# An encoder layer on one core: gates without GpSimd, first-stage loads and squares reordered, v's turns dealt out unevenly

## Chip, cores and metric

One core of a Trainium2 chip. The metric is the device time of one execution in microseconds (us); it was run three times, and a further execution was taken by the profiler.

## What is computed

One layer of a bidirectional encoder, 2048 tokens of 1024 channels, float32. Cut to the parts that the change touches:

```python
h = rms_norm(x, g_mix)                      # x * rsqrt(mean(x*x) + eps) * g
proj = h @ w_in                             # columns: RWKV part, then q, k, v of the attention
# RWKV-7 time mixing, 8 heads x 64 channels, two directions d
w_raw = w0[d] + tanh(xw) @ w2[d]
decay = exp(-exp(-softplus(-w_raw) - 0.5))
iclr = sigmoid(a0[d] + xa @ a2[d])
kk = heads(k * k_k)
kk = kk * rsqrt(sum(kk * kk) + 1e-12)
kd = k * (1 + (iclr - 1) * k_a)
b = iclr * kk
# scan over tokens, state S of 64 x 64 for each head and direction
S = S * w + (S @ -kk) b^T + v k^T ;  y = S @ r
x = x + concat(y_rwkv, y_attention) @ w_out
x = x + conv_glu(rms_norm(x, g_ffn))
```

## The kernel before

All tensors lie with channels on the 128 partitions. Each phase is a block in which every engine has an instruction stream of its own, and semaphores (`done(engine, name, n)`: wait until `name` has counted to n) order the streams. Phases follow one another behind a barrier of all engines: first stage, banded attention, RWKV projection, gates, recurrence, output projection (mix), up and down projection. A matrix product in two-part precision is three matmuls (lines 91 to 93): high by high, high by low, low by high.

**First stage** (`first_block`, lines 125 to 447). Four quarters of 512 tokens (n) by six weight tiles (m: four of q heads, one of k, one of v), 24 items g = 6n + m. For every quarter x comes in eight tiles of 128 channels into one buffer `xt` (line 185); ScalarE (ACT) squares them into two slots of `sq` (296), VectorE (DVE) adds them up in `total` (405), TensorE (PE) sums over partitions (239), ACT takes the root (301), DVE the reciprocal (`invert`, 394), GpSimd (POOL) scales x (`scale`, 373), ACT writes the high part h_hi (307) and DVE the low part h_lo (411). The next quarter's work is spread over this quarter's items: loads at m = 0, squares and additions of four tiles each at m = 1 and m = 2, PE's sum at the end of m = 2, the root there, the reciprocal at m = 3, scaling from m = 3 to 5, high and low parts at m = 4 and 5. `load_x` for tile k waits for the low part of the same tile of the quarter before, since it overwrites `xt`. Beside this every item needs its weights: `load_w(g + 3)` on SyncE's queue (SP) waits until w_lo of item g + 1 is written (188), ACT casts w_hi (313), POOL subtracts for w_lo (377), PE multiplies. Each q or k item is then squared (342), summed per head (246), rooted (319), inverted (419) and scaled (424, `normed`), and q is saved (212). In SP's stream `load_w(g + 3)` stands ahead of `load_x`.

**Gates** (`gates_block`, lines 833 to 1064). Four quarters n by eight items (two directions d by four units of 128 channels), 32 items g. PE multiplies for the decay (`p_tok`, 950) and for iclr (`p_iclr`, 953), forms the running sum over a chunk from the item before (`p_csum`, 941), and once per quarter the sum of squares per head (`p_ss`, 934), at the items in `SUMS_AT`. ACT takes two sigmoids per item (981, 985), and once per quarter logarithm and exponential for the inverse norm (972, 975; `ROOTS_AT`), each time with a change of its function table. DVE makes `keep` (1058) and `times_k` (1036), copies the running sum out of PSUM (`sums_out`, 1043), and once per quarter multiplies by the inverse norm (`unit`, 1030; `UNIT_AT`). POOL scales the keys (`raw`, 999), squares them (1004) and makes b = iclr times the unit key (1013, counted by `b1`) for each item, which can start only behind `unit`. iclr has a ring of `IRING` = 9 tiles, so ACT's sigmoid of item g waits for the product b1 of item g - 9. SP loads keys and stores seven groups of 1 MB per quarter (892), each when its parts are counted.

**Recurrence** (`recurrence_block`, lines 1067 to 1638). 32 chunks of 64 tokens, both directions. Slots c run from -9 to 31; what belongs to chunk c + 8 (exponentials, scaled keys, the gram matrix, its ring copy) is done in slot c. The inverse of a triangular matrix is solved for four chunks at once: when gram matrices 0 to 3 are masked, DVE transposes them (`turn`, 1600), and DVE itself solves this first group in slots -4 to -1 (`solve`, 1187 and 1191; parts of 31, 31, 31 and 7%); later groups are POOL's. PE can start chunk 0 (`ak_part(0)`, through line 1285, in slot -1) when ACT has made the ring copy of f = 6 (1489). The slots ahead of chunk 0, called run-up here, also transpose v: 16 turns r per direction, in which SP loads a raw tile (`load_raw`, 1215, two buffers, so that the load of r + 2 waits for turn r), PE transposes it (`v_part`, 1296), ACT copies it (1475) and stores it by its own queue (1477). The rule for which turns stand in which slot is

```python
TURNS = 3
turns = lambda c: range(max(0, (c + LAG) * TURNS), min(NCH // 2, (c + LAG + 1) * TURNS))
```

with LAG = 8. They stand at the end of a slot on PE and ACT, and on SP behind the loads of gates for slot c + 10. At slot -1 SP waits until all 16 are stored and loads v back (`load_v`, 1222 and 1225).

## Time and profile before

| | |
|---|---|
| three runs, median (range) | 3094.26 us (3088.29 to 3096.7) |
| the profiled execution: its time, its span | 3099.59 us, 3097.8 us |
| busy PE, DVE, ACT, POOL | 2801.7, 2077.6, 1340.7, 745.1 us |
| busy share of the span | 90%, 67%, 43%, 24% |
| mean granted clock of TensorE | 0.955 of full speed |
| DMA | 361.25 MB, mean 117 GB/s |
| first stage; gates; run-up | from 0, 707 and 854 us in the span |

Busy time counts instructions that run; weight loads (PEld) overlap matmuls. The granted clock is given as a share of full speed, 2.4 GHz; 0.50 is the lower level of 1.2 GHz. A row of the timeline gives start, duration, engine, line, operation with output and input, the number merged (x8), and in brackets the idle time before it and what ended it. SPq and ACTq are the queues on which these engines issue DMAs. In the groups of instructions "busy, mean ns | idle before" follow the shapes.

### The profile page before, as it was taken

The numbers are of one execution on the slowest core, as the hardware profiler recorded it, in microseconds if no ns is written. First come the engines' busy times: TensorE is split into PE (matmuls) and PEld (weight loads), VectorE is DVE, ScalarE is ACT, GpSimd is POOL, SyncE is SP. The second block draws the span as 40 slices with busy tenths as digits, with TensorE's granted clock in tenths as the row PEclk, the third lists the DMA queues.
The fourth block names the chain that finished last, engine by engine and source line by source line (L and its number), as shares of the span: only waits on it lengthen the run. The fifth ranks groups of instructions, "written<-read, shape, count | busy, mean of one in ns | idle before, by whom it ended". The sixth has DMA issues, their size and how long they took to land. (4 is left out here: it accounts for less than half of the span.)

```text
span 3097.8 us, 62311 instructions
## 1 busy us (share of the span) xinstructions
PE 2801.7 (90%) x24610; PEld 2233.2 (72%) x24610; DVE 2077.6 (67%) x3080; ACT 1340.7 (43%) x2582; POOL 745.1 (24%) x895
## 2 busy tenths in 40 slices
PE   7889989997747999997899789999799999799999
PEld 4565578884447998895666678888588888588887
DVE  5767623236756665543545878888888888588786
ACT  4547711114434554443334434444544444344443
POOL 4547700004636787741223100000000000000000
PEclk9999999998868999998999899999899999899999
DMA  4432223224784444333555232222122222636411
GB/s 129 143 92 50 50 79 73 70 54 138 298 246 147 139 143 138 107 109 124 163 181 181 79 123 83 81 82 82 55 81 80 79 80 73 249 118 211 162 36 55
DMA packets 302490, 361.25 MB, mean 117 GB/s; under 512 B 119977, under 2 KB 202409, under 8 KB 302082
## 3 DMA queue, kind: packets, MB, share of 16 engines
q1 hardware_dynamic: 297314, 352.01, 35.6%
q10 hardware_dynamic: 4896, 5.38, 0.5%
q8 instruction: 192, 3.15, 0.4%
q14 instruction: 88, 0.72, 0.1%
HBM read 254.16 MB, written 103.14 MB: 115 GB/s over the span
## 5 line engine op out<-in xcount | busy, mean ns | idle before, releaser
L99 PE MATMUL up_p<-up_b_hi,up_a_hi 128*128 128x512 f32 x1232 | 491.1, 399 | 43.3 <-ACT inv L2286 23.3
L100 PE MATMUL up_p<-up_b_lo,up_a_hi 128*128 128x512 f32 x1232 | 490.8, 398 | 0.0
L101 PE MATMUL up_p<-up_b_hi,up_a_lo 128*128 128x512 f32 x1232 | 490.1, 398 | 0.0
L99 PEld LDWEIGHTS up_p<-up_b_hi,up_a_hi 128*128 128x128 f32 x1232 | 234.0, 190 | 104.3 <-ACT inv L2286 25.0
L100 PEld LDWEIGHTS up_p<-up_b_lo,up_a_hi 128*128 128x128 f32 x1232 | 234.0, 190 | 56.0
L101 PEld LDWEIGHTS up_p<-up_b_hi,up_a_lo 128*128 128x128 f32 x1232 | 233.9, 190 | 55.6
L2729 ACT CAST down_a_hi<-down_a 128x512 fp32r<-128x512 f32 x154 | 96.0, 623 | 260.6 <-PE down_p_x L101 144.6
L2241 ACT CAST up_a_hi<-up_a_sum 128x512 fp32r<-128x512 f32 x132 | 81.3, 616 | 231.7 <-DVE up_a_sum L2400 151.4
L2744 DVE TENSOR_TENSOR down_a_lo<-down_a,down_a_hi 128x512 fp32r<-128x512 f32 x154 | 106.4, 691 | 98.5 <-ACT down_a_hi L2729 98.5
L2311 ACT ACTIVATE up_con<-up_raw,vecs_sb 128x1023 f32<-128x1023 f32 (+1 forms) x88 | 109.7, 1246 | 127.7 <-DVE up_raw L2470 84.2
L99 PE MATMUL down_p_x<-down_b_hi,down_a_hi 128*128 128x512 f32 x352 | 138.8, 394 | 20.0 <-DVE down_b_lo L2746 19.9
L2476 DVE SCALAR_TENSOR_TENSOR up_con<-up_raw,vecs_sb,up_con 128x1023 f32<-128x1023 f32 (+1 forms) x88 | 113.0, 1284 | 65.1 <-ACT up_con L2311 65.1
L815 DVE TENSOR_SCALAR rwkv_project_mix<-rwkv_project_raw_pad,rwkv_project_keep 128x2048 f32<-128x2048 f32 x13 | 16.7, 1287 | 189.8 <-ACT rwkv_project_raw_pad L776 189.8
L776 ACT COPY rwkv_project_raw_pad<-p_rwkv 128x512 f32<-128x512 f32 x56 | 32.9, 588 | 253.4 <-PE p_rwkv L93 253.4
L100 PE MATMUL down_p_x<-down_b_lo,down_a_hi 128*128 128x512 f32 x352 | 137.8, 391 | 0.0
L101 PE MATMUL down_p_x<-down_b_hi,down_a_lo 128*128 128x512 f32 x352 | 137.7, 391 | 0.0
L595 POOL TENSOR_SCALAR attention_prob<-attention_prob,attention_inv 128x384 f32<-128x384 f32 (+1 forms) x96 | 117.2, 1237 | 56.8 <-DVE attention_inv L662 56.8
L2408 DVE TENSOR_TENSOR up_a_lo<-up_a_raw,up_a_hi 128x512 fp32r<-128x512 f32 x174 | 119.2, 686 | 12.7 <-ACT up_a_hi L2241 12.7
L1191 POOL TENSOR_TENSOR rec_V<-rec_V,rec_part 128x31 f32<-128x31 f32 (+15 forms) x217 | 121.6, 561 | 17.0
L91 PE MATMUL mix_p_out<-mix_hi,mix_w_hi 128*128 128x512 f32 x256 | 111.6, 436 | 12.8 <-DVE mix_lo L1976 12.8
L1187 POOL TENSOR_TENSOR rec_part<-rec_W,rec_V 128x31 f32<-128x31 f32 (+15 forms) x217 | 116.2, 535 | 21.8 <-issue 5.6
L2408 DVE TENSOR_TENSOR up_a_lo<-up_a_sum,up_a_hi 128x512 fp32r<-128x512 f32 x132 | 91.4, 693 | 42.1 <-ACT up_a_hi L2241 32.9
(298 smaller groups left out, 7449.7 us busy)
## 6 DMA issues: line engine op xcount, KB each, us to landing
up_a_raw<-in_w_up SPq DMA_DIRECT2D x172, 256.0 KB, 2.9
rec_inp<-gate_chunks SPq DMA_DIRECT2D x64, 512.0 KB, 3.6
down_a<-in_w_down SPq DMA_DIRECT2D x88, 256.0 KB, 8.6
down_b<-act_out SPq DMA_DIRECT2D x88, 256.0 KB, 8.8
first_w<-in_w_attn SPq DMA_DIRECT2D x24, 512.0 KB, 3.6
rkv_chunks<-rwkv_project_mix SPq DMA_DIRECT2D x12, 1024.0 KB, 6.5
gate_chunks<-gates_out SPq DMA_DIRECT2D x3, 4096.0 KB, 13.4
act_out<-up_con SPq DMA_DIRECT2D x22, 512.5 KB, 2.6
```

Source lines behind the costliest of these rows:

```text
L91: pe.matmul(out, w_hi, x_hi, start=start, stop=False)
L99: pe.matmul(out, w_hi, x_hi, start=start, stop=False, skip_group_check=True)
L100: pe.matmul(out, w_hi, x_lo, start=False, stop=False, skip_group_check=True)
L101: return pe.matmul(out, w_lo, x_hi, start=False, stop=stop, skip_group_check=True)
L595: ops.tensor_scalar(prob[:, i % PB, lo:hi], prob[:, i % PB, lo:hi], inv[:, b % 2, h:h + 1], None, ALU.mult).then_inc(S[name], 1)
L1187: ops.tensor_tensor(product, W[:, below, b].unsqueeze(2).to_broadcast([P, n, b + 1]), V[:, b, cols].unsqueeze(1).to_broadcast([P, n, b + 1 ...
L1191: op = ops.tensor_tensor(V[:, below, cols], V[:, below, cols], product, ALU.add)
L2311: nc.scalar.activation(con[:, half, 0:count(g)], raw[:, half, cols(g)], ACT.Identity, scale=cw(1, half, g), bias=cb(half, g)).then_inc(S[f ...
L2408: tt(K.a_lo[i][:, :, :], of, f32(K.a_hi[i][:, :, :]), sub).then_inc(S[f"a_lo{i}"], 1)
L2476: stt(out=to, in0=raw[:, half, cols(g, -1)], scalar=cw(0, half, g), in1=to, op0=ALU.mult, op1=ALU.add).then_inc(S[f"tap1_{c}"], 1)
L2729: nc.scalar.copy(a_hi[:, s % 2], a_operand(i, k)).then_inc(S["a_hi"], 1)
L2744: tt(a_lo[:, s % 2], a_operand(i, k), a_hi[:, s % 2].bitcast(F32), sub).then_inc(S["a_lo"], 1)
```

## The change

Three parts. In the first stage SP issues the loads of x ahead of the weight load, and all eight squares and seven additions of the next quarter stand at m = 1. In the gates POOL's block is gone: DVE scales the keys (`raw`) and makes b (`times_kk`, one or two per item by `B1_AT`), ACT squares them (`squares`, by `SQUARES_AT`, ahead of the item's sigmoids) and copies the running sum, one item late. In the recurrence the sixteen turns are dealt out by a table: 1, 1, 2, 2, 4, 4 and 2 in slots -8 to -2.

```diff
--- before.py
+++ after.py
@@ -202,10 +202,10 @@
                     S["bias_out"], 16)
 
                 def body(g, n, m):
-                    if 2 <= g + 3 < ITEMS:
-                        load_w(g + 3)
                     if m == 0 and n + 1 < TN:
                         load_x(n + 1, range(KD))
+                    if g + 3 < ITEMS:
+                        load_w(g + 3)
                     if m >= 1 and is_qk(g - 1) and m - 1 < QK - 1:
                         q = g - 1
                         done(sp, "normed", qk_count(q) + 1)
@@ -351,8 +351,8 @@
                 def body(g, n, m):
                     if g + 1 < ITEMS:
                         split(g + 1)
-                    if n + 1 < TN and m in (1, 2):
-                        squares(n + 1, range(4 * (m - 1), 4 * m))
+                    if n + 1 < TN and m == 1:
+                        squares(n + 1, range(KD))
                     if g >= 1:
                         head_root(g - 1) if is_qk(g - 1) else copy_v(g - 1)
                     if n + 1 < TN and m >= 4:
@@ -435,8 +435,8 @@
                 low(0, range(KD))
 
                 def body(g, n, m):
-                    if n + 1 < TN and m in (1, 2):
-                        added(n + 1, range(4 * (m - 1), 4 * m))
+                    if n + 1 < TN and m == 1:
+                        added(n + 1, range(KD))
                     if n + 1 < TN and m == 3:
                         invert(n + 1)
                     if n + 1 < TN and m >= 4:
@@ -836,10 +836,15 @@
     CN = NT // L
     TT = NT // P
     ITEMS = 2 * RU
-    RAW_AT = {0: 1, ITEMS + 3: 2, 2 * ITEMS + 3: 3}
     ROOTS_AT = {4: 0, ITEMS + 2: 1, 2 * ITEMS - 1: 2, 3 * ITEMS - 1: 3}
     SUMS_AT = {5: 0, ITEMS + 2: 1, 2 * ITEMS - 1: 2, 3 * ITEMS - 1: 3}
     UNIT_AT = {6: 0, ITEMS + 2: 1, 2 * ITEMS - 1: 2, 3 * ITEMS - 1: 3}
+    SQUARES_AT = {1: 0, ITEMS + 1: 1, 2 * ITEMS - 2: 2, 3 * ITEMS - 2: 3}
+    RAW_AT = {ITEMS - 1: 1, 2 * ITEMS - 3: 2, 3 * ITEMS - 3: 3}
+    unit_at = {n: g for g, n in UNIT_AT.items()}
+    B1_AT = {}
+    for b in range(TN * ITEMS):
+        B1_AT.setdefault(max(b, unit_at[b // ITEMS] + b % ITEMS // 2), []).append(b)
     IRING = 9
     with ExitStack() as ctx:
         sb = lambda n, s: ctx.enter_context(nc.sbuf_tensor("gates_" + n, s, F32))
@@ -966,6 +971,19 @@
                 act.dma_start(tri[:, :, :].rearrange("p d t -> p (d t)"),
                               K.d["masks"][:, at:at + 2 * P]).then_inc(S["w_in"], 16)
 
+                def squares(n):
+                    done(act, "kk", n + 1)
+                    done(act, "kn", n)
+                    nc.scalar.activation(inv[:, :, :], kk[:, :, :], ACT.Square).then_inc(S["sq"], 1)
+
+                def sums_out(g, n, i, d, t):
+                    done(act, "csum", g + 1)
+                    chunks = P // L
+                    out_free(act, n)
+                    nc.scalar.copy(
+                        out[:, n % 2, t * chunks:(t + 1) * chunks, GATE[f"csum{d}"], :],
+                        p_csum[:, g % 2].rearrange("p u (c t) -> p c u t", t=L)).then_inc(S["csum_out"], 1)
+
                 def roots(n):
                     for u in range(0, RU, 2):
                         done(act, "ss", n * RU + u + 2)
@@ -978,46 +996,39 @@
                 for g, (n, i, d, j) in enumerate(items):
                     done(act, "tok_lora", g + 1)
                     done(act, "csum", g - 1)
+                    if g in SQUARES_AT:
+                        squares(SQUARES_AT[g])
                     nc.scalar.activation(sig[:, g % 2], p_tok[:, g % 2], ACT.Sigmoid).then_inc(S["sig"], 1)
                     done(act, "iclr_lora", g + 1)
                     done(act, "b1", g - IRING + 1)
                     done(act, "keep", g - IRING + 1)
                     nc.scalar.activation(iclr[:, g % IRING], p_iclr[:, g % 2], ACT.Sigmoid,
                                          bias=K.vec("a0", d * RU + j)).then_inc(S["iclr"], 1)
+                    if g >= 1:
+                        sums_out(g - 1, *items[g - 1])
                     if g < TN:
                         nc.scalar.activation(K.xg[:, g * NT:(g + 1) * NT], K.xg[:, g * NT:(g + 1) * NT], ACT.Sigmoid)
                     if g in ROOTS_AT:
                         act.preload_act_table_set("natural_log_exp_and_others")
                         roots(ROOTS_AT[g])
-
-            @block.gpsimd
-            def _(pool):
-                def raw(n):
-                    pool.wait_ge(S[f"k_in{n % 2}"], 16 * (n // 2 + 1))
-                    done(pool, "kn", n)
-                    for u in range(RU):
-                        op = nc.gpsimd.tensor_tensor(
-                            by_chunk(kk[:, u]), keys[:, n % 2, :, u, :],
-                            K.vec("k_k", u).unsqueeze(2).to_broadcast([P, CN, L]), ALU.mult)
-                    op.then_inc(S["kk"], 1)
-                    done(pool, "kk", n + 1)
-                    nc.gpsimd.tensor_tensor(inv[:, :, :], kk[:, :, :], kk[:, :, :], ALU.mult).then_inc(S["sq"], 1)
-
-                raw(0)
-                for g, (n, i, d, u) in enumerate(items):
-                    if g in RAW_AT:
-                        raw(RAW_AT[g])
-                    done(pool, "iclr", g + 1)
-                    done(pool, "kn", n + 1)
-                    out_free(pool, n)
-                    nc.gpsimd.tensor_tensor(out[:, n % 2, :, group(f"b1_{d}") + u, :], by_chunk(iclr[:, g % IRING]),
-                                            out[:, n % 2, :, group("kk") + u, :], ALU.mult).then_inc(S["b1"], 1)
+                sums_out(len(items) - 1, *items[-1])
 
             @block.vector
             def _(dve):
                 nc.vector.memset(row[64:128, 0:NT], 1.0).then_inc(S["ones"], 1)
                 nc.vector.tensor_scalar(less[:, :], K.vec("k_a"), -1.0, 1.0, ALU.mult, ALU.add).then_inc(
                     S["less"], 1)
+
+                def raw(n):
+                    dve.wait_ge(S[f"k_in{n % 2}"], 16 * (n // 2 + 1))
+                    for u in range(RU):
+                        op = nc.vector.tensor_scalar(by_chunk(kk[:, u]), keys[:, n % 2, :, u, :], K.vec("k_k", u),
+                                                     None, ALU.mult)
+                    op.then_inc(S["kk"], 1)
+
+                def times_kk(g, n, i, d, u):
+                    nc.vector.tensor_tensor(out[:, n % 2, :, group(f"b1_{d}") + u, :], by_chunk(iclr[:, g % IRING]),
+                                            out[:, n % 2, :, group("kk") + u, :], ALU.mult).then_inc(S["b1"], 1)
 
                 def copy_row(n):
                     at = slice(n * NT, (n + 1) * NT)
@@ -1037,15 +1048,9 @@
                                             by_chunk(keep[:, g % 2]), keys[:, n % 2, :, u, :],
                                             ALU.mult).then_inc(S["kd"], 1)
 
-                def sums_out(g, n, i, d, t):
-                    done(dve, "csum", g + 1)
-                    chunks = P // L
-                    nc.vector.tensor_copy(
-                        out[:, n % 2, t * chunks:(t + 1) * chunks, GATE[f"csum{d}"], :],
-                        p_csum[:, g % 2].rearrange("p u (c t) -> p c u t", t=L)).then_inc(S["csum_out"], 1)
-
                 dve.wait_ge(S["less"], 1)
                 copy_row(0)
+                raw(0)
                 for g, (n, i, d, u) in enumerate(items):
                     if g == 1:
                         nc.vector.memset(row[64:128, NT:], 1.0).then_inc(S["ones"], 1)
@@ -1058,9 +1063,13 @@
                     nc.vector.tensor_scalar(keep[:, g % 2], iclr[:, g % IRING], K.vec("k_a", u), less[:, u:u + 1],
                                             ALU.mult, ALU.add).then_inc(S["keep"], 1)
                     times_k(g, n, i, d, u)
-                    sums_out(g, n, i, d, u)
                     if g in UNIT_AT:
                         unit(UNIT_AT[g])
+                    for b in B1_AT.get(g, ()):
+                        done(dve, "kn", items[b][0] + 1)
+                        times_kk(b, *items[b])
+                    if g in RAW_AT:
+                        raw(RAW_AT[g])
         end_phase(nc, S)
 
 
@@ -1088,8 +1097,8 @@
     PARTS = (0.31, 0.62, 0.93, 1.0)
     SLOTS = range(-LAG - 1, NCH)
     live = lambda c: 0 <= c < NCH
-    TURNS = 3
-    turns = lambda c: range(max(0, (c + LAG) * TURNS), min(NCH // 2, (c + LAG + 1) * TURNS))
+    TURNED_BY = (0, 1, 2, 4, 6, 10, 14, NCH // 2)
+    turns = lambda c: range(TURNED_BY[c + LAG], TURNED_BY[c + LAG + 1]) if 0 <= c + LAG < len(TURNED_BY) - 1 else ()
     with ExitStack() as ctx:
         def sb(n, *s):
             return [ctx.enter_context(nc.sbuf_tensor(f"rec_{n}{d}", [P, *s], F32)) for d in range(2)]
```

## Rows read from the trace of the kernel before

**Rows 1.** Windows: us, busy (x) of PE, PEld, DVE, ACT, POOL; clock; DMA; GB/s.
```profile
0.00:218.00 218.00, 178.75 (x651) 124.95 (x652) 150.73 (x98) 104.27 (x159) 105.67 (x60) 0.95 0.41 126
...
707.00:854.00 147.00, 108.99 (x416) 61.47 (x416) 100.59 (x119) 70.65 (x93) 81.14 (x52) 0.88 0.63 230
854.00:957.00 103.00, 48.53 (x952) 46.85 (x954) 65.76 (x161) 31.53 (x95) 31.69 (x42) 0.65 0.76 222
```

**Rows 2.** A wait of PE, 36 to 215 us: us in total, times, longest.
```profile
PE first_p_ss L239 <- DVE first_total L405: 9.1, 3, 3.5
```

**Rows 3.** One window of 2 us in the first stage.
```profile
154.00:156.00 2.00, 2.00 (x5) 1.19 (x5) 1.97 (x1) 1.13 (x2) 0.00 (x0) 0.50 0.00 0
```

**Rows 4.** Timeline of the first stage: start, us, engine, line, operation [idle before].
```profile
38.91 3.97 SPq L185 DMA_DIRECT2D first_xt<-in_xT  x8
52.37 3.07 DVE L405 TENSOR_TENSOR first_total<-first_total,first_sq 128x512 f32<-128x512 f32 x4
...
61.53 3.34 DVE L394 RECIPROCAL first_inv<-first_inv 128x512 f32<-128x512 f32 x1
76.06 2.52 POOL L377 TENSOR_TENSOR first_w_lo<-first_w,first_w_hi 128x1024 fp32r<-128x1024 f32 x1 [1.56 <-ACT first_w_hi L313]
```

**Rows 5.** Groups of instructions, 708 to 842 us (gates): busy us, mean ns.
```profile
L1036 DVE TENSOR_TENSOR gates_out<-gates_keep,gates_keys 128x512 f32<-128x512 f32 x32 | 38.6, 1205 | 1.1
...
L1004 POOL TENSOR_TENSOR gates_inv<-gates_kk 128x2048 f32<-128x2048 f32 x4 | 15.1, 3763 | 0.3
...
L1030 DVE TENSOR_TENSOR gates_out<-gates_kk,gates_inv 128x512 f32<-128x512 f32 x16 | 9.9, 681 | 0.0
...
L975 ACT ACTIVATE gates_inv<-gates_inv 128x1024 f32<-128x1024 f32 x8 | 8.5, 1057 | 0.3
...
L981 ACT ACT_TABLE_LOAD x5 | 6.4, 1283 | 3.4 <-PEq L453 3.3
```

**Rows 6.** Timeline of the gates on ACT, PE and SP's queue.
```profile
736.60 0.60 ACT L981 ACTIVATE gates_sig<-gates_p_tok 128x512 f32<-128x512 f32 x1
...
754.56 0.69 ACT L985 ACTIVATE gates_iclr<-gates_p_iclr,vecs_sb 128x512 f32<-128x512 f32 x1 [9.44 <-POOL gates_out L1013]
...
766.28 0.60 ACT L981 ACTIVATE gates_sig<-gates_p_tok 128x512 f32<-128x512 f32 x1
...
793.03 0.60 ACT L981 ACTIVATE gates_sig<-gates_p_tok 128x512 f32<-128x512 f32 x1
...
819.72 0.60 ACT L981 ACTIVATE gates_sig<-gates_p_tok 128x512 f32<-128x512 f32 x1
...
753.31 3.78 PE L934 MATMUL gates_p_ss<-gates_inv,consts_sb 128*128 128x512 f32 x4 [4.46 <-POOL gates_inv L1004]
...
799.90 1.02 PE L950 MATMUL gates_p_tok<-lora,gates_row 128*128 128x512 f32 x2
...
802.51 1.02 PE L950 MATMUL gates_p_tok<-lora,gates_row 128*128 128x512 f32 x2
...
793.26 48.88 SPq L892 DMA_DIRECT2D gate_chunks<-gates_out  x5
```

**Rows 7.** A window of 4 us at the end of the gates.
```profile
844.00:848.00 4.00, 0.00 (x0) 0.00 (x0) 0.00 (x0) 0.00 (x0) 0.00 (x0) 0.50 1.02 399
```

**Rows 8.** Timeline of the recurrence's run-up on PE, DVE and ACT.
```profile
866.47 3.00 PE L1296 MATMUL rec_bank<-consts_sb,rec_toks 64*64 64x64 f32 x64
...
886.29 2.27 PE L1296 MATMUL rec_bank<-consts_sb,rec_toks 64*64 64x64 f32 x32 [6.51 <-DMA rec_toks<-rkv_chunks]
...
939.24 3.68 PE L1285 MATMUL rec_bank<-rec_ar,rec_k 64*64 64x128 f32 x32 [8.10 <-ACT rec_g L1489]
...
902.87 1.97 DVE L1600 STREAM_TRANSPOSE rec_W<-rec_E 128x1024 f32<-128x1024 f32 x1
...
938.83 0.52 ACT L1489 COPY rec_g<-rec_bank 128x128 f32<-128x128 f32 x2 [7.74 <-DVE rec_E L1592]
```

**Rows 9.** DMA issues, 700 to 960 us: times, KB each, median us to landing.
```profile
rec_toks<-rkv_chunks SPq DMA_DIRECT2D x32, 128.0 KB, 5.8
```

## Prediction

> **What bounds the kernel now.** I read the profile's page first. TensorE (PE) is busy 90% of the span and the chain that ended last lies in the down projection, which the change leaves alone. So a gain can only come from stretches where PE is not the bound. The windows [rows 1] show three such stretches, those that the diff touches: the first stage, with PE busy 178.75 of 218 us; the gates, 108.99 of 147; and the run-up of the recurrence, 48.53 of 103 at a mean clock of 0.65. What each stretch gives is then the time by which its last handover to PE comes earlier.
>
> First stage. PE's waits [rows 2]: 9.1 us in three waits for the sum of squares (L405), one per quarter of tokens but the last. After such a wait the granted clock is 0.50 [rows 3], the 1.2 GHz level: PE had stood for up to 3.5 us [rows 2].
>
> Gates. One item of PE's work takes 2.61 us (799.90 to 802.51) [rows 6], 32 items 83.5 us, in a stretch of 147. What stretches it is POOL. ACT waits 9.44 us for POOL's product b1 (the ring of nine iclr tiles is full), and PE 4.46 us for POOL's squares, after which four matmuls take 3.78 us [rows 6]. DVE's product into gates_out takes 1205 ns in the mean, while its sibling L1030, which runs while POOL stands still, takes 681 [rows 5].
>
> Run-up. In each slot PE makes three turns of v, and before the turns are done it can't start the next slot's gram. Their loads come late: 6.51 us of waiting at 886.29 [rows 8], 5.8 us from issue to landing [rows 9]. The first group's transpose (turn) therefore starts at 902.87, and PE's first work for chunk 0 at 939.24, released by the ring copy of f=6, which waits for DVE [rows 8].
>
> **First stage, step by step.** SP issues x's eight DMAs (3.97 us of issuing) [rows 4] ahead of load_w(g+3). Before, they stood behind load_w, which waits for w_lo; now each needs only its own tile's low part, so in the first quarter they go out one by one as those are written, all before 38.91, where the first went [rows 4]. load_w(g+3) still waits for the same w_lo and is not late; the q saves behind both are not due yet. No instruction is added. All eight squares and seven adds now run in m=1: four adds take 3.07 us [rows 4], 0.77 each, so about 6.2 us for the batch. It ends near 46 us, long before PE wants the sum, and the 9.1 us of waits go.
>
> What is late next: DVE and POOL in their order. In the first quarter the inverse (61.53) [rows 4] can start when DVE is through with the second head, about 59.2; from there scale, high part, the split on ACT and the w_lo on POOL that starts at 76.06 [rows 4] follow one another, and I find it at 73.5: 2.6 us. In the second quarter the batch of squares delays DVE's first head reciprocal by about 1.8 us, and with two reciprocals more the inverse is no earlier than before; only w_lo, not held up by ACT any more, is: 2.0 us. In the third the same 2.0 plus 1.4, by which the low clock lasted longer there [rows 3]. Sum 8.0. Bounds: 3 if DVE's order eats more, 10 if the lost clock comes back in full.
>
> **Gates, step by step.** Removed from POOL: 32 b1 products, 16 raw products, 4 squares. DVE gets the 32 products at 681 ns and 16 scalings at no more than that (back to back 0.6), and loses 32 copies of about the same length, which ACT takes. No row has these operations on their new engines; the nearest is L1030's 681 ns [rows 5], which overlaps its neighbour by some 0.08. I bound them by 0.5 and 0.7 us and take 0.6. DVE then has about 57 us of items, 10 of units and 9 of scalings, under PE's 83.5, and nothing doubles it. ACT per item has sigmoid 0.6, sigmoid 0.69 and a copy near 0.6, back to back 1.6 (the copy is an estimate from the sigmoid of its size): inside 2.61. The four squares are 2048 wide; from 1057 ns for 1024 [rows 5] I take 1.9 us, against 3763 on POOL [rows 5].
>
> But they now stand in ACT's queue ahead of the sigmoid that PE waits for, at items 1, 9, 14 and 22, and each waits for DVE's scalings at the end of an earlier item. I followed sigmoid, copy, product, scaling, squares. Item 5's sigmoid: 734.4, before 736.60. Item 9's waits for the squares to 748.7, so PE is idle 3.8 us where it was 4.46, and I count a short low clock. Item 11's: 761.5, before 766.28. Item 16's (idle 3.5 us at item 14): 785.9, before 793.03. Item 24's: here the old kernel's squares hardly held PE up, the new one has scaling plus squares in the way, and the gain falls from 7.1 to 4.5: 815.2, before 819.72 [rows 6]. The tail is the stores: the last five run from 793.26 to 842 [rows 6]; the last quarter's 7.3 MB at 399 GB/s [rows 7] are 18.4 us, so of the 2.6 us by which the last item's outputs follow its sigmoid sooner only 1.1 stay. Sum 5.6. Bounds: 0, if the two long idles cost the clock for as long as before, 9, if the clock stays up.
>
> **Run-up, step by step.** Sixteen turns as before, in slots of 1, 1, 2, 2, 4, 4, 2 and not 3, 3, 3, 3, 3, 1. The same loads, ACT copies and stores, elsewhere in each queue. Before gram(3), and so before the first transpose, stand four turns and not nine. The slots then go by the gates' loads, ACT's exponentials and POOL's keys, and I find the transpose at about 884 where it was 902.87: 19 us. From it to the ring copy of f=6 took 35.9 us (902.87 to 938.83) [rows 8], DVE busy throughout, three parts of the solve among it: 919.8. Beside this run the turns: eight turn pairs at 5.5 to 8 us (load 5.8 us [rows 9], then 1.5 of matmuls). By hand the last one ends at 917 to 924, so PE starts chunk 0 near 921.5: 17.5 us. Bounds: 9, if the turns of the slots of four lag by a load each; 21, if only DVE counts. load_v(0) follows the last store of v and is read only after chunk 0's masks and the transposes back; if that cover were gone it would cost a load, some 5 us.
>
> Here a rule can be weighed. The row says 5.8 us for 128 KB. The Trainium skill, "DMA: Bandwidth & Descriptors", anatomy of one DMA, gives about 2.0 us plus bytes over 436 GB/s, an estimate of 2.3 us. By that the turns would never be last and the run-up would give 19 us. The row is measured under this load, so it decides.
>
> **Sum.** 8.0 + 5.6 + 17.5 = 31.1 us, all of it ahead of work that follows in sequence. The profiled execution took 3099.59 us, which gives 3068.5. It stood 5.3 above the median of the runs shown (3094.26), against which I forecast: 3063.
>
> **Rivals.** (A) The turns become the bound in slots of four. For it: 6.51 us of waiting and 2.27 of matmuls, 8.8 for a pair [rows 8]; against it: the gates' loads stand ahead in only half the pairs now. At 8.8 us for each pair, eight of them from 866.47 end near 937, and the run-up gives only 2 to 4 us: about 3077. Chance 0.15.
>
> (B) The gates gain nothing or lose some, since squares and scalings in ACT's and DVE's queues make as much idle time as POOL did: run-up and first stage alone, 25 us, with up to 8 lost in the gates: 3069 to 3077. Chance 0.22.
>
> (C) Each Square in the gates needs a change of ACT's table, one in and one out: 8 loads of 1283 ns, as ACT has them around the logarithms [rows 5], about 10 us: 3073. Against it: in the first stage squares and roots alternate without a load. The Trainium skill, "ScalarE: Activation LUTs", table sets, lists relu, copy, identity and abs as in every set, and doesn't name square. Chance 0.07.
>
> (D) Slower. PE's clock in the gates falls at item 9's idle and doesn't rise again. At 0.50 an item costs 2.61 us more; over the 23 items from there 60 us, against 25.5 gained elsewhere: about 3128. It decides from 10 items at the low level on. Against it: after 4.46 us of idle items came at 2.61 again (799.90 to 802.51) [rows 6]. Chance 0.02.
>
> (E) The change doesn't do what it says: x's loads come no earlier in later quarters, since they wait for the low parts there, and the turns move only inside the same time. 5 to 8 us of gain in all: 3088, no change. Chance 0.04.
>
> **How the numbers follow.** My case has 0.50. The range runs from gains of 42 (all upper bounds, 40, and a little) to 10 (A with B's worst): 3052 to 3084. A measurement of this kernel can tell some 0.3% from no change, 9.3 us. A, B, C and mine lie above that: faster 0.93; E and the edge of A with B: 0.05; slower 0.02.
>
> **What would show it.** PE's waits for L405 gone, the inverse of the second quarter hardly earlier. In the gates POOL idle, L1036 near 0.69 us, PE idle some 3 to 4 us at items 9 and 14. The first transpose 17 to 18 us after the first turn and not 36; chunk 0's first matmuls 55 us after it and not 73. I am wrong if the run-up gives under 9 us or the gates over 9.

## The result, and the profile after

The changed kernel took 3056.41 us in the median of 4 runs (3050.63 to 3061.84); the kernel before, on the same chip, 3095.48 (3088.29 to 3097.17). The ratio is 0.9867, with an interval of 0.9846 to 0.9888: 39 us saved, where 31.1 were forecast. The profiled execution of after is the quickest of its four, 3050.63 us (span 3048.9); that of before stood 4 us above its median. So the two profiles lie 48.9 us apart, 10 more than the medians, and a reader who explains all of it with the change explains too much.

Busy time in the whole execution, from the page of after:

```profile
PE 2789.9 (92%) x24610; PEld 2226.5 (73%) x24610; DVE 2058.0 (68%) x3096; ACT 1363.4 (45%) x2618; POOL 665.4 (22%) x843
```

The windows below have [rows 1]'s columns: length, busy time of PE, PEld, DVE, ACT and POOL, granted clock, DMA share and GB/s. They cover the first stage, the gates and the run-up up to chunk 0.

```profile
0.00:218.00 218.00, 176.42 (x662) 121.76 (x662) 158.40 (x102) 106.41 (x162) 104.28 (x60) 0.97 0.43 129
701.00:836.00 135.00, 105.34 (x416) 60.53 (x416) 78.02 (x138) 92.54 (x129) 0.00 (x1) 0.92 0.68 250
836.00:903.00 67.00, 37.72 (x738) 35.71 (x740) 54.91 (x137) 25.68 (x77) 27.51 (x36) 0.64 0.94 282
```

In the gates POOL is empty and ACT has gained what it and DVE exchanged; the stretch is 135 us and not 147 [rows 1]. The run-up ends after 67 us; in the kernel before PE reached chunk 0 at 939.24 [rows 8], 85.2 us after the recurrence's first instruction at 854.08.

**First stage.** PE's waits from 36 to 215 us, in total, times and longest. Before, beside the 9.1 us in three waits for the sum of squares [rows 2]:

```profile
PE first_p_proj L91 <- POOL first_w_lo L377: 10.0, 8, 1.6
```

After:

```profile
PE first_p_proj L91 <- POOL first_w_lo L377: 15.5, 13, 1.6
PE first_p_proj L91 <- DVE h_lo L411: 4.3, 7, 0.7
PE first_p_v L254 <- ACT first_raw L339: 3.8, 1, 3.8
```

The wait for L405 is gone. Those for w_lo are 5.5 us longer than in the kernel before: part of the gain goes into the next resource, POOL's low parts of the weights. The timeline, to be read against [rows 4]:

```profile
25.39 11.43 SPq L185 DMA_DIRECT2D first_xt<-in_xT  x8
...
43.32 4.67 DVE L405 TENSOR_TENSOR first_total<-first_total,first_sq 128x512 f32<-128x512 f32 x6 [0.76 <-ACT first_sq L296]
56.86 3.34 DVE L394 RECIPROCAL first_inv<-first_inv 128x512 f32<-128x512 f32 x1
...
103.72 3.35 DVE L394 RECIPROCAL first_inv<-first_inv 128x512 f32<-128x512 f32 x1
...
71.71 2.35 POOL L377 TENSOR_TENSOR first_w_lo<-first_w,first_w_hi 128x1024 fp32r<-128x1024 f32 x1 [1.88 <-ACT first_w_hi L313]
```

x's loads go out from 25.39 on, one by one; the inverse of the second quarter starts at 56.86 (before 61.53), that of the third at 103.72 (before 108.05), and the w_lo behind the former at 71.71 and not 76.06.

**Gates.** ACT's squares and the sigmoids behind them:

```profile
740.36 1.91 ACT L977 ACTIVATE gates_inv<-gates_kk 128x2048 f32<-128x2048 f32 x1 [2.57 <-DVE gates_kk L1025]
742.18 0.58 ACT L1001 ACTIVATE gates_sig<-gates_p_tok 128x512 f32<-128x512 f32 x1
...
753.38 0.60 ACT L1001 ACTIVATE gates_sig<-gates_p_tok 128x512 f32<-128x512 f32 x1
...
762.43 1.91 ACT L977 ACTIVATE gates_inv<-gates_kk 128x2048 f32<-128x2048 f32 x1 [4.02 <-DVE gates_kk L1025]
...
775.85 0.60 ACT L1001 ACTIVATE gates_sig<-gates_p_tok 128x512 f32<-128x512 f32 x1
...
791.59 1.91 ACT L977 ACTIVATE gates_inv<-gates_kk 128x2048 f32<-128x2048 f32 x1 [2.88 <-PE gates_p_tok L955]
```

ACT stands 2.57, 4.02 and 2.88 us ahead of three squares (items 9, 14 and 22), as DVE scales the keys at the end of the item before. The third is put down to PE, but it ends right behind DVE's scalings, which ran from 789.75 for 1.67 us. PE itself stood 1.31 us for item 9's sigmoid and 2.76 us for item 14's. The squares need no table load of their own: ACT has nine loads in the gates, as many as before. DVE's product into gates_out (L1047) takes 692 ns in the mean, where it was 1205 [rows 5]; 32 products b1 take 684 ns.

**Run-up.**

```profile
848.89 1.95 PE L1305 MATMUL rec_bank<-consts_sb,rec_toks 64*64 64x64 f32 x32
...
881.89 3.68 PE L1305 MATMUL rec_bank<-consts_sb,rec_toks 64*64 64x64 f32 x64 [4.81 <-ACT rec_vtok L1484]
...
902.42 0.68 PE L1305 MATMUL rec_bank<-consts_sb,rec_toks 64*64 64x64 f32 x16 [0.41 <-DMA rec_toks<-rkv_chunks]
902.91 1.95 PE L1294 MATMUL rec_bank<-rec_ar,rec_k 64*64 64x128 f32 x32
```

```profile
864.96 2.00 DVE L1609 STREAM_TRANSPOSE rec_W<-rec_E 128x1024 f32<-128x1024 f32 x1
```

```profile
901.37 0.41 ACT L1498 COPY rec_g<-rec_bank 128x128 f32<-128x128 f32 x2
```

From the first turn the transpose comes after 16.1 us (before 36.4) and chunk 0 after 54.0 (before 72.8) [rows 8]. Turns and solve now end together: DVE's last mask ends at 901.25, the ring copy of f=6 starts at 901.37, the last turn's matmuls at 902.42, chunk 0 at 902.91.

### The profile page after: what moved, and what is told of

The parts are those of the page before. It is cut to its first block and busy times, and to the rows that moved or that the text cites. A ratio compares the mean times of both kernels' runs of the same rounds, so it can differ in the third digit from the quotient of the medians.

```text
span 3048.9 us, 62296 instructions
## 1 busy us (share of the span) xinstructions
PE 2789.9 (92%) x24610; PEld 2226.5 (73%) x24610; DVE 2058.0 (68%) x3096; ACT 1363.4 (45%) x2618; POOL 665.4 (22%) x843
## 5 line engine op out<-in xcount | busy, mean ns | idle before, releaser
L99 PEld LDWEIGHTS up_p<-up_b_hi,up_a_hi 128*128 128x128 f32 x1232 | 233.7, 190 | 103.7 <-ACT inv L2295 24.6
L2485 DVE SCALAR_TENSOR_TENSOR up_con<-up_raw,vecs_sb,up_con 128x1023 f32<-128x1023 f32 (+1 forms) x88 | 113.1, 1285 | 65.9 <-ACT up_con L2320 65.9
L99 PE MATMUL down_p_x<-down_b_hi,down_a_hi 128*128 128x512 f32 x352 | 138.3, 393 | 19.8 <-DVE down_b_lo L2755 19.7
```

The source lines that it names most:

```text
L99: pe.matmul(out, w_hi, x_hi, start=start, stop=False, skip_group_check=True)
L2485: stt(out=to, in0=raw[:, half, cols(g, -1)], scalar=cw(0, half, g), in1=to, op0=ALU.mult, op1=ALU.add).then_inc(S[f"tap1_{c}"], 1)
```

## Experiments

Each ratio is against runs of the kernel before on the same chip, with its 95% interval; e1 to e4 ran on one chip, e5 to e12 on another. The table holds the stage lengths of all profiles, in us: up to attention's first matmul; gates; from the gates' start to item 31's first sigmoid; run-up (recurrence's first instruction to chunk 0); loop (chunk 0 to the output projection).

| profile | first | gates | item 31 | run-up | loop |
|---|---|---|---|---|---|
| before | 226.2 | 146.7 | 128.1 | 85.2 | 538.8 |
| e1_first | 216.9 | 151.4 | 132.8 | 82.5 | 537.6 |
| e2_gates | 229.3 | 138.0 | 121.5 | 83.1 | 537.5 |
| e3_turns | 225.2 | 154.1 | 136.2 | 65.4 | 535.8 |
| after | 217.1 | 134.8 | 119.4 | 67.1 | 530.4 |
| e4_all | 216.9 | 137.0 | 121.6 | 68.0 | 530.9 |
| e5_pool_squares | 216.2 | 132.8 | 116.4 | 66.5 | 543.9 |
| e6_scalings | 219.9 | 131.0 | 114.6 | 67.6 | 541.2 |
| e7_turns_late | 217.0 | 136.7 | 121.3 | 76.3 | 540.6 |
| e8_turns_even | 217.1 | 136.8 | 121.4 | 69.6 | 544.0 |
| e9_loads | 226.2 | 154.1 | 135.5 | 83.5 | 545.2 |
| e10_squares | 220.1 | 154.0 | 135.4 | 81.7 | 548.3 |
| e11_scalings_first | 218.4 | 126.7 | 110.3 | 65.9 | 541.2 |
| e12_both | 217.2 | 126.3 | 110.9 | 67.1 | 543.7 |

**The three parts, each alone (e1 to e3), and all again (e4).** The edits are the diff's hunks for the first stage, the gates and the recurrence.

> The first stage's hunk alone, on the kernel before. Theory (the three gains add, each spent in its own stretch): attention's first instruction comes 9 us earlier than before, of which 1 to 2 us go back in attention, so 7.5 to 9.5 us in the time: ratio 0.997 to 0.9975. Rival (the first stage's gain is eaten behind it, since attention starts at the low clock after the new idle time of TensorE): ratio 0.998 to 1.000, with the stage 9 us shorter and attention as much longer.

> The gates' hunk alone, on the kernel before. Theory: 11.8 us by the stage boundaries of the profile of after (146.7 to 134.8 us), ratio 0.996 to 0.9965. Rival (the prediction's own 5.6 us was right for the work itself, and the other 6 us are chance, such as the low clock that the gates of before happened to meet in its one profile): ratio 0.998 to 0.9985 and a stage of about 141 us.

> The table of v's turns alone, on the kernel before. Theory: the run-up 18 us shorter (from the recurrence's first instruction to chunk 0's first matmul 67 us and not 85), the loop behind it as before: ratio 0.994 to 0.9945. Rival (the 8.5 us by which the recurrence's loop was shorter in the profile of after come from the table too, since all loads of a chunk are further ahead at chunk 0): 26 us, ratio 0.9915, and a loop of about 530 us and not 539.

> The changed kernel again, for the variation from execution to execution. Theory: ratio 0.987 as before, and a second profile whose stage boundaries repeat the 9.1, 11.8 and 18.1 us within 0.5 us each, while the untouched loop and the mix stage come out up to 10 us different. Rival (the loop and the mix stage are shorter because of the change): they repeat within 1 us too.

Measured: e1 0.9975 (0.9963 to 0.9987), e2 0.9961 (0.9943 to 0.9979), e3 0.9944 (0.9925 to 0.9962), e4 0.9883 (0.9865 to 0.9901). Against 3100.31 us these are 7.7, 12.1, 17.4 and 36.3 us; the three ratios multiplied give 0.9880. The gains add, and each has its own stretch. e1 and e3 came out as their first theories had it, though e1's interval ends just beyond its rival's 0.998. In e1 attention took 173.5 us where before has 171.0, but e2, with the old first stage, has 173.6: nothing shows that it gives back what the first stage gains.

e2 speaks for the first theory by its time, but its stage took 138.0 us and not 134.8. The five profiles with the old gates show what lies behind this: 146.7, 151.4, 154.1, 154.1 and 154.0 us. The one profile I had forecast from was the quickest of them. In it PE's sums of squares at item 15 came back to full speed at once, in e3_turns they did not (the first row of each fence is the wait for POOL's squares):

```profile
782.51 3.78 PE L934 MATMUL gates_p_ss<-gates_inv,consts_sb 128*128 128x512 f32 x4 [6.59 <-POOL gates_inv L1004]
787.50 1.98 PE L934 MATMUL gates_p_ss<-gates_inv,consts_sb 128*128 128x512 f32 x4 [1.20 <-ACT gates_inv L972]
```

```profile
784.38 3.78 PE L934 MATMUL gates_p_ss<-gates_inv,consts_sb 128*128 128x512 f32 x4 [6.67 <-POOL gates_inv L1004]
789.37 3.51 PE L934 MATMUL gates_p_ss<-gates_inv,consts_sb 128*128 128x512 f32 x4 [1.21 <-ACT gates_inv L972]
```

The same four matmuls, after the same waits, take 1.98 us in one and 3.51 in the other. In the window from 780 to 796 us of e3_turns the granted clock is 0.68; over the like stretch of before 0.84. First e3_turns, then before:

```profile
780.00:796.00 16.00, 10.41 (x22) 4.72 (x23) 6.72 (x5) 5.21 (x5) 10.99 (x7) 0.68 0.59 238
```

```profile
781.40:797.40 16.00, 13.68 (x45) 7.02 (x46) 8.22 (x10) 9.15 (x11) 9.85 (x8) 0.84 0.80 292
```

e4 repeated the first stage (9.3 us), but the run-up (17.2) was 0.9 us off and the gates were 2.2 us longer than in after, where 0.5 was expected. There too it is a short low clock, here behind item 9's idle time; after had none, and PE had stood for 3.01 us in e4 and for 1.31 in after. First e4_all, then after, each from some 41 to 45 us behind the gates' start:

```profile
740.00:744.00 4.00, 3.07 (x10) 2.55 (x11) 3.17 (x7) 3.94 (x8) 0.00 (x0) 0.54 1.00 272
```

```profile
742.00:746.00 4.00, 2.88 (x12) 1.57 (x12) 3.17 (x6) 3.98 (x8) 0.00 (x0) 1.00 0.99 273
```

The loop came out short again in e4 (530.9), which was the rival's result, and the runs leave that rival standing in part. On the other chip the same recurrence code takes 543.9 and 541.2 us in e5 and e6, so most of the spread from 530 to 548 us isn't the change's. But within each chip's runs the loop with a new table is the shorter one: 535.8 and 530.9 us against 537.6 and 537.5, and 540.6 to 544.0 against 545.2 and 548.3 (before and after: 538.8 and 530.4). Some us of it may come from the table; e3's time, 17.4 us for a run-up 19.8 us shorter than in the profile of before, shows no such gain. It was not tried.

**Which half of the first stage (e9, e10).** Both on the kernel before.

```diff
# e9_loads (squares stay: m in (1, 2))
-                    if 2 <= g + 3 < ITEMS:
-                        load_w(g + 3)
                     if m == 0 and n + 1 < TN:
                         load_x(n + 1, range(KD))
+                    if g + 3 < ITEMS:
+                        load_w(g + 3)
# e10_squares (loads stay behind load_w); DVE's `added` in the same way
-                    if n + 1 < TN and m in (1, 2):
-                        squares(n + 1, range(4 * (m - 1), 4 * m))
+                    if n + 1 < TN and m == 1:
+                        squares(n + 1, range(KD))
```

> The kernel before with only x's loads put ahead of the weight loads; squares and adds stay split over the second and third item. Theory (the two edits need each other: early data are of no use while the last four squares stand in the third item): the sum of squares is complete when it was, PE's waits for L405 stay above 6 of 9.1 us, and attention starts 0 to 3 us earlier: ratio 0.999 to 1.000. Rival (the loads' place is what counted): waits for L405 under 2 us and attention 7 to 9 us earlier, ratio 0.9975.

> The kernel before with only the squares and adds of x brought together in the second item; x's loads stay behind the weight loads. Theory: ACT now stands through the landing of all eight tiles (42.5 us and later in the profile of before) ahead of the head's root and the copy that PE waits for; PE's waits for L405 go, but 2 to 4 us per quarter come back in waits for ACT's copies, and attention starts 0 to 4 us earlier: ratio 0.9985 to 1.000. Rival (the batch alone is the gain, the loads are early enough): 7 to 9 us, ratio 0.9975.

Measured: e9 0.9997 (0.9985 to 1.0009); e10 0.9985 (0.9973 to 0.9996), 4.7 us. The first theory holds for the loads: PE still waits 8.8 us for L405, though ACT squares from 38.95 on, since the last four squares stand behind the third item:

```profile
PE first_p_ss L239 <- DVE first_total L405: 8.8, 3, 3.2
```

In e10 no wait for L405 is left: the squares' place alone removes it. It brings attention 6.1 us earlier by the profile (220.1), between the 0 to 4 of the theory and the 7 to 9 of its rival, and 4.7 us in the time. What the late loads cost is in ACT's queue: it stands 3.50 us for x's first tile, and the copy that PE wants (L339) comes at 50.08; with the loads ahead, in e4, at 47.65. PE's longest waits are then those for w_lo:

```profile
PE first_p_proj L91 <- POOL first_w_lo L377: 16.9, 14, 1.6
```

```profile
42.34 0.63 ACT L296 ACTIVATE first_sq<-first_xt 128x512 f32<-128x512 f32 x1 [3.50 <-DMA first_xt<-in_xT]
...
50.08 0.58 ACT L339 COPY first_raw<-first_p_proj 128x512 f32<-128x512 f32 x1
```

So the loads are worth nothing alone and some 3 us once the squares are together (e1's 7.7 less 4.7; the intervals overlap, so the time doesn't show it; the profiles' 216.9 and 220.1 differ by as much).

**Where the gates' gain comes from (e5, e6, e11).** All on the changed kernel. In e5 POOL keeps scalings and squares, and only b1 and the copies have moved:

```diff
+            @block.gpsimd
+            def _(pool):
+                for n in range(TN):
+                    pool.wait_ge(S[f"k_in{n % 2}"], 16 * (n // 2 + 1))
+                    done(pool, "kn", n)
...
-                    if g in SQUARES_AT:
-                        squares(SQUARES_AT[g])
```

> The changed kernel, but POOL keeps the 16 scalings by k_k and the four squares, each batch started as soon as the unit vectors of the quarter before are done; only the b1 products have left it. Theory (what cost the gates before was the ring of b1 products: ACT's waits for them, and the squares late behind them on POOL): POOL is free when a batch is due, which then takes 8.9 us from the unit vectors (5.3 and 3.6 by the profile of before), less than the four or five items of 2.6 us to the sums. So no wait for POOL is left, ACT has no squares in its queue, and item 31's sigmoid comes 4 to 7 us earlier after the stage's start than the 121.6 us of the changed kernel: ratio 0.9860 to 0.9870. Rival (squares and scalings on POOL were the cost, and POOL beside DVE doubles DVE's products): PE waits 4 us and more for POOL's squares at items 10, 15 and 23, item 31's sigmoid comes at 126 us or later, ratio 0.990.

Measured: 0.9857 (0.9835 to 0.9879), item 31 at 116.4 us, 5.2 earlier than in e4. The theory holds for the size and fails in one point: PE does wait for POOL, 3.95 us at item 10 and 2.78 at item 23 (POOL's last batch waited for its keys till 784.43):

```profile
744.59 3.66 PE L937 MATMUL gates_p_ss<-gates_inv,consts_sb 128*128 128x512 f32 x4 [3.95 <-POOL gates_inv L1018]
...
793.73 1.98 PE L937 MATMUL gates_p_ss<-gates_inv,consts_sb 128*128 128x512 f32 x4 [2.78 <-POOL gates_inv L1018]
```

The ring's wait of 9.44 us [rows 6] is gone all the same. What cost the gates was thus the b1 products on POOL, as far as e5 tells: the copies of the running sum moved in the same edit, and no run parts the two. Squares and scalings, where the change puts them, cost 3 us (against after) to 5 us (against e4) more than on POOL by the profiles; the times, with intervals that overlap, don't show it. DVE pays for POOL's company here too, in groups of e5 and of e4 (busy us, mean ns):

```profile
L1027 DVE TENSOR_TENSOR gates_out<-gates_iclr,gates_out 128x512 f32<-128x512 f32 x32 | 32.4, 1029 | 0.1
L1044 DVE TENSOR_TENSOR gates_out<-gates_keep,gates_keys 128x512 f32<-128x512 f32 x32 | 28.3, 884 | 1.1
```

```profile
L1047 DVE TENSOR_TENSOR gates_out<-gates_keep,gates_keys 128x512 f32<-128x512 f32 x32 | 22.1, 692 | 1.1
L1030 DVE TENSOR_TENSOR gates_out<-gates_iclr,gates_out 128x512 f32<-128x512 f32 x32 | 21.4, 685 | 0.1
```

1029 ns against 685. The Trainium skill, "SBUF — State Buffer", who interferes with whom, says that a DVE instruction with two inputs in SBUF contends with a GpSimd instruction that reads SBUF. These rows agree.

e6 does the scalings of two quarters one item earlier; e11 does all three batches earlier still, ahead of the item's b1 products (with a wait of DVE for its own unit vectors):

```diff
-    RAW_AT = {ITEMS - 1: 1, 2 * ITEMS - 3: 2, 3 * ITEMS - 3: 3}
+    RAW_AT = {ITEMS - 1: 1, 2 * ITEMS - 4: 2, 3 * ITEMS - 4: 3}    # e6
+    RAW_AT = {ITEMS - 2: 1, 2 * ITEMS - 5: 2, 3 * ITEMS - 4: 3}    # e11
...
+                    if g in RAW_AT:                                # e11: ahead of b1
+                        raw(RAW_AT[g])
```

> The changed kernel with the scalings of the third and fourth quarter one item earlier on DVE (after items 12 and 20 and not 13 and 21). Theory (ACT's squares at items 14 and 22 wait for the scalings at the end of DVE's queue): ACT's waits of 4.02 and 2.88 us ahead of them fall below 1.5 us, and item 31's sigmoid comes 3 to 5 us earlier than 121.6. Rival (PE is ahead by no more than its waits, and what those squares lose comes back at the units and roots): the sigmoid of item 31 moves by less than 1.5 us, though the waits for the scalings go.

> The changed kernel with the scalings by k_k right behind the unit vectors where their data is there: after items 6, 11 and 20 and not 7, 13 and 21, and ahead of the b1 products of the same item. Theory (ACT's squares wait for DVE's queue, and that alone makes PE's idle time at items 9, 14 and 22): none of ACT's waits ahead of the squares of items 9 and 14 is over 1 us, and item 31's sigmoid comes at 111 to 114 us after the stage's start (121.6 in the changed kernel, 114.6 with the scalings one item earlier): ratio 0.985 to 0.986. Rival (b1 products that come later hold ACT's ring of nine iclr tiles up, as POOL did before): a wait of ACT for DVE at items 9 to 11, and the sigmoid at 115 us or later.

Measured: e6 0.9861 (0.9833 to 0.9888), item 31 at 114.6 us, 7.0 earlier than in e4 and 4.8 earlier than in after. 3 to 5 were expected against e4, which had the short low clock behind item 9; e6, like after, had none. Item 14's wait was still 2.23 us, not under 1.5. e11 0.9838 (0.9817 to 0.9860), item 31 at 110.3 us: 11.3 us earlier than in e4, 9.1 earlier than in after, and beyond the range of the theory. The theory holds in its waits and was too low in their worth; the rival falls. The squares wait for nothing but PE's next product:

```profile
736.90 1.91 ACT L977 ACTIVATE gates_inv<-gates_kk 128x2048 f32<-128x2048 f32 x1 [0.27 <-PE gates_p_tok L955]
755.24 1.91 ACT L977 ACTIVATE gates_inv<-gates_kk 128x2048 f32<-128x2048 f32 x1 [0.28 <-PE gates_p_tok L955]
...
781.39 1.91 ACT L977 ACTIVATE gates_inv<-gates_kk 128x2048 f32<-128x2048 f32 x1 [0.28 <-PE gates_p_tok L955]
```

ACT's waits in e4 add to 11.2 us (4.26, 4.02 and 2.88), nearly the 11.3 gained, but the two aren't the same thing. Up to item 31's sigmoid, first in e4_all, then in e11:

```profile
698.62:820.22 121.60, 104.57 (x399) 59.79 (x400) 75.22 (x131) 90.11 (x125) 0.00 (x0) 0.93 0.64 233
```

```profile
699.83:810.16 110.33, 100.26 (x399) 57.91 (x400) 74.96 (x131) 89.98 (x125) 0.00 (x0) 0.97 0.71 256
```

PE's idle time fell by 7.0 us (17.0 to 10.1), and the same 399 matmuls took 4.3 us less at a clock of 0.97 and not 0.93. So PE had work in hand for some of ACT's waiting, and the rest of the gain is the clock, which falls less. e11 is the best version found, and e12 is its equal; e11's interval does not touch e4's, though it does touch that of the first measurement of after (0.9846 to 0.9888).

**Is there a better table of turns (e7, e8, e12)?** On the changed kernel, e12 on e11.

```diff
-    TURNED_BY = (0, 1, 2, 4, 6, 10, 14, NCH // 2)
+    TURNED_BY = (0, 0, 1, 2, 4, 8, 12, NCH // 2)     # e7
+    TURNED_BY = (0, 2, 4, 6, 8, 11, 14, NCH // 2)    # e8
+    TURNED_BY = (0, 1, 2, 4, 7, 11, 15, NCH // 2)    # e12
```

> The changed kernel with the turns of v one slot later (0, 1, 1, 2, 4, 4, 4 and not 1, 1, 2, 2, 4, 4, 2). Theory (the last turns, each behind its load, and DVE's chain of transpose and solve end together, at 902.4 and 901.4 us in the profile of after; so no table gains more): the transpose comes 2 us earlier, the last turn 2 to 6 us later, and the run-up takes 68 to 73 us where it was 67.1. Rival (DVE's chain alone sets the end): the run-up is 2 us shorter, 65 us, with the transpose.

> The changed kernel with the turns of v handed out early: 2, 2, 2, 2, 3, 3, 2. Eight of them stand before the fourth gram, and so before the transpose, where it was six. Theory: the transpose comes 5 to 8 us later (6 to 8 us for a pair of turns behind its loads), DVE's 36 us follow it, and the run-up takes 71 to 75 us, while PE hardly waits for a load near the end. Rival (the turns alone set the end, so that what counts is how early the first start): the run-up is 65 us or less.

> The same with the turns of v in slots of 1, 1, 2, 3, 4, 4, 1 and not 1, 1, 2, 2, 4, 4, 2. Theory (turns and DVE's solve end within 1 us of each other, so that no table wins): the run-up takes 66 to 68.5 us as with the table of the change, and the time is that of the run with the old table within 2 us. Rival (the last slot of two turns behind the solve still costs): 64.5 to 65.5 us.

(e8's text counts one slot too many: six turns stand before the fourth gram, where the change has four.) Measured: e7 0.9920 (0.9897 to 0.9943), run-up 76.3 us; e8 0.9888 (0.9859 to 0.9916), 69.6 us; e12 0.9840 (0.9821 to 0.9859), 67.1 us, against e11's 65.9, as its first theory had it. In e7 the turns set the end: a whole slot waits, and the last turn runs straight into chunk 0. In e8 it is DVE: all turns are done, and PE waits for the ring copy. First e7, then e8:

```profile
880.08 3.68 PE L1305 MATMUL rec_bank<-consts_sb,rec_toks 64*64 64x64 f32 x64 [8.46 <-ACT rec_vtok L1484]
...
908.62 3.68 PE L1305 MATMUL rec_bank<-consts_sb,rec_toks 64*64 64x64 f32 x64 [4.65 <-DMA rec_toks<-rkv_chunks]
912.06 3.15 PE L1294 MATMUL rec_bank<-rec_ar,rec_k 64*64 64x128 f32 x32
```

```profile
902.67 0.68 PE L1305 MATMUL rec_bank<-consts_sb,rec_toks 64*64 64x64 f32 x16 [0.38 <-DMA rec_toks<-rkv_chunks]
905.40 1.96 PE L1294 MATMUL rec_bank<-rec_ar,rec_k 64*64 64x128 f32 x32 [2.04 <-ACT rec_g L1498]
```

Both rivals fall. e7 lost 9 us where 1 to 6 were expected: rival A's mechanism is real, but the change's table stops short of it. e8 lost 2.5 and not 4 to 8, as its transpose came only 4.1 us later after the recurrence's start (33.3 against 29.2).

## Why the prediction was right, and where its sizes were off

The case I took held; the median, 3056.41 against 3063, lies in the range. Of the 8 us by which the saving was forecast too small, the gates are 6.

**First stage, 8.0.** 9.1 us in the profile, 7.7 in e1's time. The step to the second quarter's inverse was short: I had it at 59.2 and w_lo at 73.5; they came at 56.86 and 71.71, 4.4 us gained and not 2.6. I had kept the second head's product behind POOL at its old length, 2.87 us in the profile of before; it now took 0.75. The batch of squares and adds ended at 47.99 and not near 46, which held nothing up. The later quarters gave 1.5 us where I had 2.0, and 2.8 where I had 3.4, from w_lo to w_lo. "No earlier than before" for their inverse holds only when it is counted from the quarter before: in the span the next one came 4.3 us earlier, as much as the whole quarter had moved. As a sign to look for, "the inverse of the second quarter hardly earlier" is wrong. The waits for the sum go with the place of the squares (e10), and the loads ahead do nothing for them by themselves (e9); the prediction began its steps with the loads, had priced both edits together and couldn't tell.

**Gates, 5.6.** This is the term that was mis-sized: 11.8 us between the two profiles, 12.1 in e2's time, beyond my upper bound of 9, and by my own text I am wrong there. The walk through the changed gates was good. Measured from the stage's start, item 5's sigmoid was put at 27.0 us, item 9's at 41.3, item 11's at 54.1, item 16's at 78.5, item 24's at 107.8; e4 has 27.9, 41.6, 54.5, 77.1 and 105.8, with the short low clock that I had counted. Between the two profiles the forecast was short by 4.1 us at item 24, which came at 103.7, and by 2.1 in the tail. At item 24 I had counted a low clock behind item 9 that after did not have (PE stood 1.31 us there and 2.76 at item 14, where I had put 3.8 and 3.5), and the scalings take 1.67 us for four, 0.42 each and not 0.6. For the time, the base failed too: item 24 stood at 112.3 us in the one profile of before and at 117.1 to 120.4 in the four others with the old gates. "0, if the two long idles cost the clock for as long as before" took their cost from an execution in which it was small. The tail: I had 1.1 us by the throughput of the last quarter's stores, while from item 31's sigmoid to the recurrence's start it is 18.6 us before and 15.4 after, 3.2 us. Before, the last store went out at 841.78, 6.3 us behind that sigmoid, when DVE had made its last copy of the running sum (841.07); after, at 823.88, 3.5 us behind it. From there to the recurrence's start it is 12 us in both, so the throughput ate nothing of it.

**Run-up, 17.5.** 18.1 us between the profiles, 17.4 in e3's time. The transpose came 16.1 us after the first turn (17.8 in e4; forecast 17 to 18), chunk 0 after 54.0 (forecast 55). The last turn ended at 903.10, 54.2 us after the first began, within the 51 to 58 of the forecast's 917 to 924.

**The rule on DMA times.** By the 2.3 us for 128 KB that I had estimated from the Trainium skill, "DMA: Bandwidth & Descriptors", anatomy of one DMA, the turns would never have been last. The page gives that fit for DMAs issued from GpSimd, and these are issued from SyncE, with the DMA engines busy 94% of the run-up; no run here has such a load alone. After, the loads of v took 4.8 us in the median (the row below, from the DMA issues), PE waited 9.8 us for them in six waits, and e7 shows turns that are last. The row was the right choice; its 5.8 was a little high for this run.

```profile
rec_toks<-rkv_chunks SPq DMA_DIRECT2D x32, 128.0 KB, 4.8
```

**The rivals.** A (turns the bound) is what e7 makes happen, not the change. B was half right: squares and scalings do make idle time, 11.2 us of ACT's waits in e4, but what left POOL had cost more. C is out: no table load stands at a square. D is out: after item 9's idle time in e4 the window from 748 to 752 us has the clock at 1.00 again. E is out by e1 and e3.

## What to carry to other kernels

Before pricing a stage, read it in several executions of the old kernel: here the gates in their old code varied by 7.4 us over five profiles, and the loop by 18 over fourteen, on different chips, more than some of the terms being forecast. When work is handed from a slow engine to the queues of two quick ones, its place in those queues is worth nearly as much as the hand-over: three batches moved by one or two items, and ahead of the products b1, gave 9 to 11 us in the profiles, where the whole hand-over had given 12. And two chains that meet at one point (turns and solve) are in balance when both slower tables lose, by different waits.

## What I had not expected of the hardware

After the same idle time TensorE's granted clock comes back sooner or later from one execution to the next: four matmuls took 1.98 us in one and 3.51 us in another, after waits of 6.59 and 6.67 us. Two of DVE's products, 685 ns each while POOL is empty, took 5.53 us together beside POOL's scalings and square, in the profile of e5. And ACT runs a square of 128x2048 in 1.91 us between sigmoids with no table load, half of the 3.76 that POOL took [rows 5].
